# Two sets of workspaces per head and block, other PSUM banks, and another filter norm in a retention and Hyena block

### What is the reference?

```python
def hyena_filter_fft(...):
    ...
    h = h * jnp.exp(-t[:, None, None, None] * jnp.abs(decay.astype(F32))[None])
    h_fwd, h_bwd = h[:, 0], h[:, 1]
    k = jnp.concatenate([h_fwd, jnp.zeros((1, HY_ORDER, D_HY), F32), h_bwd[1:][::-1]], axis=0)
    k = k / (jnp.sum(jnp.abs(k), axis=0, keepdims=True) + FILTER_EPS)
    return jnp.fft.rfft(k, axis=0)

def step(R, qkv):          # retention, one chunk
    s = jnp.einsum('bihd,bjhd->bhij', qc, kc) * intra[None]
    o = jnp.einsum('bhij,bjhe->bihe', s, vc) + jnp.einsum('bihd,bhde->bihe', qc, R) * xi[None, :, :, None]
    R = R * chunk_decay[None, :, None, None] + jnp.einsum('bjhd,bjhe->bhde', kc * zeta[None, :, :, None], vc)
    return R, o
```

### Which lines change?

The retention workspaces (QT, KT, Vh, R, on, yr and so on) are allocated twice, and head h uses set h % 2. The Hyena workspaces are allocated twice in the prompt passes and once in the sample pass. The score matmul uses bank 2 (sample) or 5 (prompt) where it alternated between 0 and 1. The filter's matmul and the Nyquist matmul move from bank 4 to 7, the filter's transform from banks 2 and 3 to 7 and 6. The sum of absolute values is no longer made by a matmul in each time tile: it is added up in hsum, and one f32 matmul with ones at the end sums it over the partitions.

```diff
@@ retention
-                    QT = sb([128, Tm], BF16, ph); KT = sb([128, Tm], BF16, ph)
...
+                    def mk_ws():
+                        w_ = {}
+                        w_["QT"] = sb([128, Tm], BF16, ph); w_["KT"] = sb([128, Tm], BF16, ph)
...
+                        w_["Rf"] = [sb([128, 128], F32, ph) for _ in range(2)]
+                        w_["Rb"] = [sb([128, 128], F32, ph) for _ in range(2)]
...
+                        return w_
+
+                    WS = [mk_ws(), mk_ws()]
                     for h in range(8):
+                        w_ = WS[h % 2]
...
-                            sbk = 2 + (g_ % 2) if not sample else (g_ % 2)
-                            sbk = g_ % 2
+                            sbk = 2 if sample else 5
@@ Hyena
+                    HWS = [mk_hws()] if sample else [mk_hws(), mk_hws()]
                     for cb in range(8):
+                        w_ = HWS[cb % len(HWS)]
...
                         for tt in range(nt):
-                            S.op("pe", lambda e: e.matmul(pbank[4][:, :], h2T[:, tt * 128:(tt + 1) * 128], w3s[:], start=True, stop=True),
-                                 r=[H2B, W3B], w=PB(4))
+                            S.op("pe", lambda e: e.matmul(pbank[7][:, :], h2T[:, tt * 128:(tt + 1) * 128], w3s[:], start=True, stop=True),
+                                 r=[H2B, W3B], w=PB(7))
                             S.op("act", lambda e: e.activation(Et[:], adec[:], AF.Exp, scale=negt[:, tt:tt + 1]), r=[ADB, DB], w=[ETB])
-                            S.op("dve", lambda e: e.tensor_tensor(hts[:], pbank[4][:, :], Et[:], ALU.mult), r=PB(4) + [ETB], w=[HTB])
+                            S.op("dve", lambda e: e.tensor_tensor(hts[:], pbank[7][:, :], Et[:], ALU.mult), r=PB(7) + [ETB], w=[HTB])
                             if tt == 0:
                                 S.op("dve", lambda e: e.memset(hts[0:1, 256:512], 0.0), w=[HTB])
-                            S.op("act", lambda e: e.activation(habs[:], hts[:], AF.Abs), r=[HTB], w=[HAB])
-                            S.op("pe", lambda e: e.matmul(pbank[5][:, :], ones_b[:], habs[:], start=(tt == 0), stop=(tt == nt - 1)),
-                                 r=[CB, HAB], w=PB(5))
+                                S.op("act", lambda e: e.activation(hsum[:], hts[:], AF.Abs), r=[HTB], w=[HAB])
+                            else:
+                                S.op("act", lambda e: e.activation(habs[:], hts[:], AF.Abs), r=[HTB], w=[HAB])
+                                S.op("dve", lambda e: e.tensor_tensor(hsum[:], hsum[:], habs[:], ALU.add), r=[HAB], w=[HAB])
                             S.op("dve", lambda e: e.tensor_tensor(s_bf[:, tt, :], hts[:, 0:256], hts[:, 256:512], ALU.add), r=[HTB], w=[SDB])
                             S.op("dve", lambda e: e.tensor_tensor(d_bf[:, tt, :], hts[:, 0:256], hts[:, 256:512], ALU.subtract), r=[HTB], w=[SDB])
-                        S.op("act", lambda e: e.activation(tmpn[:], pbank[5][:, 256:512], AF.Copy), r=PB(5), w=[RNB])
-                        S.op("dve", lambda e: e.scalar_tensor_tensor(rn[:, 0:256], pbank[5][:, 0:256], FILTER_EPS, tmpn[:], ALU.add, ALU.add), r=PB(5) + [RNB], w=[RNB])
+                        S.op("dve", lambda e: e.tensor_tensor(tmpn[:], hsum[:, 0:256], hsum[:, 256:512], ALU.add), r=[HAB], w=[RNB])
+                        S.op("pe", lambda e: e.matmul(pbank[7][:, 0:256], ones_f[:], tmpn[:], start=True, stop=True), r=[CB, RNB], w=PB(7))
+                        S.op("dve", lambda e: e.tensor_scalar(rn[:, 0:256], pbank[7][:, 0:256], FILTER_EPS, None, ALU.add), r=PB(7), w=[RNB])
                         S.op("dve", lambda e: e.reciprocal(rn[:, 0:256], rn[:, 0:256]), r=[RNB], w=[RNB])
...
                         for ft in range(nt):
-                            bank = 2 + ft % 2
+                            bank = 7 - ft % 2
...
                         for tt in range(nt):
-                            S.op("pe", lambda e: e.matmul(pbank[4][0:1, 0:256], nyqc[:, tt:tt + 1], s_bf[:, tt, :], start=(tt == 0), stop=(tt == nt - 1)),
-                                 r=[DB, SDB], w=PB(4), sig=(tt == nt - 1))
+                            S.op("pe", lambda e: e.matmul(pbank[7][0:1, 0:256], nyqc[:, tt:tt + 1], s_bf[:, tt, :], start=(tt == 0), stop=(tt == nt - 1)),
+                                 r=[DB, SDB], w=PB(7), sig=(tt == nt - 1))
```

More of the change, by code:

```diff
@@ L669, in run_pass @@
-                    QFB, KFB, T1B, T2B = Buf("QTf"), Buf("KTf"), Buf("t1"), Buf("t2")
[L670 to L673, removed]
-                    for h in range(8):
+                    QFB, KFB, T1B, T2B = Buf("QTf"), Buf("KTf"), Buf("t1"), Buf("t2")
+                    def mk_ws():
+                        w_ = {}
+                        w_["QT"] = sb([128, Tm], BF16, ph); w_["KT"] = sb([128, Tm], BF16, ph)
+                        w_["Qxf"] = sb([128, Tm], BF16, ph); w_["Qxb"] = sb([128, Tm], BF16, ph)
+                        w_["Vh"] = sb([128, NT, 128], BF16, ph); w_["Gh"] = sb([128, NT, 128], BF16, ph)
+                        w_["Kzf"] = sb([128, NT, 128], BF16, ph); w_["Kzb"] = sb([128, NT, 128], BF16, ph)
+                        w_["Rf"] = [sb([128, 128], F32, ph) for _ in range(2)]
+                        w_["Rb"] = [sb([128, 128], F32, ph) for _ in range(2)]
+                        w_["Rfb"] = sb([128, NT, 128], BF16, ph); w_["Rbb"] = sb([128, NT, 128], BF16, ph)
+                        w_["Sm"] = [sb([128, 128], BF16, ph) for _ in range(2)]
+                        w_["on"] = sb([128, NT, 128], F32, ph)
+                        w_["st6"] = sb([128, NT, 6], F32, ph); w_["mv"] = sb([128, NT, 2], F32, ph); w_["rsd"] = sb([128, NT], F32, ph)
+                        w_["yr"] = sb([128, NT, 128], BF16, ph)
+                        for nm in ("QB", "KB_", "QXB", "VB_", "GB_", "KZB", "RFbB", "RBbB", "ONB", "STB", "YRtB"):
+                            w_[nm] = Buf(nm)
+                        w_["RFB"] = [Buf("Rf0"), Buf("Rf1")]; w_["RBB"] = [Buf("Rb0"), Buf("Rb1")]
+                        w_["SMB"] = [Buf("Sm0"), Buf("Sm1")]
+                        return w_
@@ new lines, in run_pass @@
+                    WS = [mk_ws(), mk_ws()]
+                    for h in range(8):
+                        w_ = WS[h % 2]
+                        QT, KT, Qxf, Qxb, Vh, Gh, Kzf, Kzb = (w_[k] for k in ("QT", "KT", "Qxf", "Qxb", "Vh", "Gh", "Kzf", "Kzb"))
+                        Rf, Rb, Rfb, Rbb, Sm, on, st6, mv, rsd, yr = (w_[k] for k in ("Rf", "Rb", "Rfb", "Rbb", "Sm", "on", "st6", "mv", "rsd", "yr"))
+                        QB, KB_, QXB, VB_, GB_, KZB, RFbB, RBbB, ONB, STB, YRtB = (w_[k] for k in ("QB", "KB_", "QXB", "VB_", "GB_", "KZB", "RFbB", "RBbB", "ONB", "STB", "YRtB"))
+                        RFB, RBB, SMB = w_["RFB"], w_["RBB"], w_["SMB"]
@@ L858, in run_pass @@
                     dump(f"h2T{pi}", h2T[0:64, 0:128], [H2B])
[L860 to L875, removed]
-                    for cb in range(8):
+                    def mk_hws():
+                        w_ = {}
+                        w_["w3s"] = sb([65, 512], F32, ph); w_["adec"] = sb([128, 512], F32, ph)
+                        w_["Et"] = sb([128, 512], F32, ph); w_["hts"] = sb([128, 512], F32, ph); w_["habs"] = sb([128, 512], BF16, ph)
+                        w_["hsum"] = sb([128, 512], F32, ph)
+                        w_["s_bf"] = sb([128, nt, 256], BF16, ph); w_["d_bf"] = sb([128, nt, 256], BF16, ph)
+                        w_["rn"] = sb([128, 512], F32, ph); w_["tmpn"] = sb([128, 256], F32, ph)
+                        w_["Ksp"] = sb([128, nt, 512], BF16, ph); w_["Knyq"] = sb([1, 256], F32, ph)
+                        w_["raw"] = sb([128, Tm], F32, ph)
+                        w_["x1c"] = sb([128, Tm], BF16, ph); w_["x2c"] = sb([128, Tm], BF16, ph); w_["uu"] = sb([128, Tm], F32, ph)
+                        w_["u_bf"] = sb([128, Tm], BF16, ph)
+                        w_["u_tm"] = sb([128, NT, 128], BF16, ph)
+                        w_["ta"] = sb([128, 512], F32, ph); w_["tb_"] = sb([128, 512], F32, ph)
+                        w_["Yre"] = sb([128, nt, 128], BF16, ph); w_["Yim"] = sb([128, nt, 128], BF16, ph); w_["Ynq"] = sb([1, 128], BF16, ph)
+                        w_["yT"] = sb([128, Tm], BF16, ph)
+                        for nm in ("W3B", "ADB", "ETB", "HTB", "HAB", "SDB", "RNB", "KSB", "RAWB", "X1B", "X2B", "UB", "UBB", "UTB", "TAB", "TBB", "YB", "YTB"):
+                            w_[nm] = Buf(nm)
+                        return w_
@@ new lines, in run_pass @@
+                    HWS = [mk_hws()] if sample else [mk_hws(), mk_hws()]
+                    for cb in range(8):
+                        w_ = HWS[cb % len(HWS)]
+                        w3s, adec, Et, hts, habs, s_bf, d_bf, rn, tmpn, Ksp, Knyq, raw = (w_[k] for k in ("w3s", "adec", "Et", "hts", "habs", "s_bf", "d_bf", "rn", "tmpn", "Ksp", "Knyq", "raw"))
```

(14 more changed lines are left out.)

### Where does the old version spend its time?

The page is one execution under the profiler, slowest core; times in us unless marked ns, Lnnn a source line. Parts: engine busy times, 40 slices in busy tenths (PEclk is TensorE's granted clock), DMA queues, the critical chain, the costliest instruction groups (busy, mean ns, idle before and its releaser), DMA issues.

```text
span 6881.7 us, 64714 instructions; the slowest of 8 cores (6863.5 to 6881.7 us)
## 1 busy us (share of the span) xinstructions
PE 4134.1 (60%) x21736; PEld 2182.1 (32%) x21736; DVE 2113.7 (31%) x4339; ACT 1290.9 (19%) x2427; POOL 254.7 (4%) x486
## 2 busy tenths in 40 slices
PE   2624455376667656575343556949943435595998
PEld 1212222144344433452221223424422212242443
DVE  0023333233333321330212443145222234422451
ACT  1022222111111111210221121122112211112221
POOL 0000000000000000000000000000000000000000
PEclk8557777678778778798676667969976666687999
DMA  5942110200000038697121113838842211165686
GB/s 99 173 104 38 25 25 10 52 12 12 12 14 18 13 75 152 111 171 143 43 53 29 37 35 67 149 77 152 145 114 49 39 38 35 33 122 105 123 148 134
DMA packets 93942, 513.93 MB, mean 75 GB/s; under 512 B 13491, under 2 KB 22645, under 8 KB 39342
## 3 DMA queue, kind: packets, MB, share of 16 engines
q0 software_dynamic: 69072, 452.51, 37.8%
q1 hardware_dynamic: 24546, 57.30, 2.4%
HBM read 947.56 MB, written 14.68 MB: 140 GB/s over the span
## 4 chain that ended last, share of the span: by engine, by line
PE 50%; DVE 16%; DMA 15%; ACT 9%; issue 8%; DVEq 1%; SPq 0%; ACTq 0%; POOLq 0%; POOL 0%
PE pb L1128 10%; PE pb L1154 5%; PE pb L1054 4%; PE pb L706 4%; PE pb L683 4%; PE pb L924 3%; DMA ring<-wada 3%; PE pb L881 2%; DVE t L584 2%; DMA ring<-wup 2%; PE pb L1059 2%; PE pb L976 2%; PE pb L947 2%; DMA stout<-t 2%; PE pb L1078 1%
## 5 line engine op out<-in xcount | busy, mean ns | idle before, releaser
L1128 PE MATMUL pb<-t,ring 128*128 128x512 bf16 (+1 forms) x4224 | 798.6, 352 | 76.0 <-DMA ring<-wup 41.5
L1128 PEld LDWEIGHTS pb<-t,ring 128*128 128x128 bf16 x4224 | 423.0, 101 | 450.9 <-issue 91.2
L1154 PE MATMUL pb<-ring,t 128*128 128x512 bf16 (+1 forms) x1936 | 428.4, 382 | 23.0 <-DMA ring<-wdn 12.4
L579 PE MATMUL pb<-t 128*128 128x128 bf16 (+1 forms) x480 | 53.3, 299 | 519.0 <-ACT t L574 519.0
L924 PE MATMUL pb<-t,ring 128*128 128x512 bf16 x1536 | 346.0, 387 | 0.0
L706 PE MATMUL pb<-ring,t 128*128 128x256 bf16 x2048 | 264.3, 286 | 110.9 <-ACT t L711 110.9
L1054 PE MATMUL pb<-t,ring 128*128 128x512 bf16 (+1 forms) x1536 | 306.1, 362 | 38.7 <-DMA ring<-wmg 38.7
L593 DVE SCALAR_TENSOR_TENSOR t<-pb,t 128x510 f32<-128x510 f32 (+1 forms) x264 | 174.4, 661 | 413.3 <-ACT t L590 413.3
L590 ACT ACTIVATE t<-pb,t 128x512 f32<-128x512 f32 (+1 forms) x264 | 163.0, 617 | 648.8 <-PE pb L1128 648.8
L683 PE MATMUL pb<-t,ring 128*128 128x512 bf16 x1024 | 270.8, 428 | 22.4 <-DVE t L584 14.5
L1154 PEld LDWEIGHTS pb<-ring,t 128*128 128x128 bf16 (+1 forms) x1936 | 184.2, 97 | 267.0 <-issue 51.1
(11 more groups left out here) (211 smaller groups left out, 5579.9 us busy)
## 6 DMA issues: line engine op xcount, KB each, us to landing
ring<-wup POOLq DMA_DIRECT2D x132, 1024.0 KB, 9.6
ring<-wdn POOLq DMA_DIRECT2D x60, 1024.0 KB, 11.6
ring<-wada POOLq DMA_DIRECT2D x48, 1024.0 KB, 20.2
ring<-wmg POOLq DMA_DIRECT2D x48, 1024.0 KB, 10.3
ring<-wqk POOLq DMA_DIRECT2D x24, 1024.0 KB, 8.2
ring<-wvg POOLq DMA_DIRECT2D x24, 1024.0 KB, 8.7
ring<-whyA POOLq DMA_DIRECT2D x24, 1024.0 KB, 8.5
ring<-wmb POOLq DMA_DIRECT2D x48, 512.0 KB, 9.6
```

Of the source, the lines that this page charges most:

```text
L1128: S.op("pe", lambda e: e.matmul(pbank[bank][:, 0:Tw], wu[:, kc, i_ * 128:(i_ + 1) * 128], h2[:, kc, :], start=(kc == 0), stop=(kc == 15)), ...
L1154: S.op("pe", lambda e: e.matmul(pbank[base + ti][0:rr, :], actT[:, j, r0:r0 + rr], wd[:, jj, :], start=(j == 0), stop=last), r=[ACB, wb], ...
```

### How fast was the old version?

| what | value |
|---|---|
| time, median of 3 | 7007.38 us (6877.15 to 7324.91) |
| the profiled execution's own time | 6883.17 us |
| its span, slowest core | 6881.7 us |
| spans of the 8 cores | 6863.5 to 6881.7 us |
| mean granted TensorE clock | 0.759 to 0.762 of full speed |
| busy: TensorE matmul, VectorE, ScalarE | 60%, 31%, 19% |
| L881, the filter's matmul, 65x512 f32, in two halves | 192 halves, mean 1072 ns |

### Did it help?

The kernel now needs 0.64% more time.

The kernel after takes 6927.54 us (median of 10 runs, 6914.92 to 7293.1), the kernel before 7041.97 us (median of 10, 6876.47 to 7324.91). The ratio is 1.0064, with a 95% interval of 1.0049 to 1.0079: on some 6,878 us, 44 us slower (34 to 54).

What follows compares the result with a forecast made beforehand. The prediction took chains of short dependent steps handed between TensorE, VectorE and ScalarE, not buffers, as the bound. It summed 86 + 21 - 58 - 6 to about +43 us on 6,880 us: 6,930 us, range 6,870 to 7,070 us.

Steps and rivals of the forecast that it cites:

- the eps add: End of the filter loop: an add of 0.4 us, counted because bank 7 is used again, within the 3.6 us more.
- The sum's base: Whole kernel: the time before the change, 6,880 us, to which the forecast difference of about +43 us was added.
- Retention: 0 us: Retention: a second workspace or another bank for the scores lets nothing start earlier, 0 us.
- The shorter step: Filter loop: a step falls from 4.21 to about 3.4 us, giving back 58 us over sample and prompt blocks.
- The end of the loop: Filter, after the last product: about 5.6 us where it was 2.04, 3.6 more in 24 blocks, 86 us.
- The Nyquist matmul waits for the reciprocal: Prompt blocks: the Nyquist matmul on bank 7 waits for reciprocal and scaling, 1.3 us in 16 blocks, 21 us.
- The block's start off bank 4: Prompt blocks: they start 0.4 us earlier off bank 4, a gain of 6 us.

### Why was the prediction right in its sum and wrong in its parts?

**The main cause.** The kernel is 44 us slower because, in the Hyena filter, bank 7 holds the filter matmul, the new norm, a transform tile and the Nyquist matmul one after the other, so TensorE, which works in order, waits for VectorE to empty it. With the new norm alone, in a bank of its own, the kernel was 20 us faster than before; with bank 7 shared it is 40 to 44 us slower. The traces of the two put those 60 us in three places: 18.0 us ahead of the transforms, waiting for the eps add; 20.0 us ahead of the Nyquist matmul, waiting for the reciprocal and the scaling; and 23.0 us (366.6 for 343.6) in the projections behind, of which more start at 1.2 GHz because TensorE had idled. Together 61.0 us; smaller differences of either sign are left out. With the Nyquist matmul alone moved into a transform's bank in the kernel before, it took 64 us more.

**The time and its direction.** Forecast were +43 us on 6,880 us, so 6,930 us; measured were 44 us more and a median of 6927.54 us. But the 6,930 us stood below the printed median of before, 7007.38 us. Set against that number it reads as a gain of 1.1%, and the kernel lost 0.64%. The sum's base, 6,880 us, was the right one, and the text should have said outright that the printed median was not the base and that it forecast a loss.

**The step that failed.** The prediction laid the loss on the new norm and priced the shared bank at too little. Its terms were 86 us for a longer end of the filter loop against 58 us given back by shorter steps, +28 us. Of these, 10 us (0.4 in 24 blocks) were the eps add, which stands in TensorE's way only because of bank 7; so the norm by itself stood at about +18 us, and alone it measured -20 us. The bank stood at 31 us, this add and the Nyquist matmul's 21 us, and measured 61 us. Three sizes made this: the shorter steps gave back 83 us and not 58, the eps add's wait cost about 23 us and not 10, and the slower projections (20 us) were put at nothing without a reason. The errors cancel; that the sum came within 1 us of the measured difference is luck.

**Retention: 0 us.** Right. With the workspaces and score banks alone the kernel took 2 us more, within what is measured. The reason given, that TensorE's last operation of a head depends on the others, is read from the program and was not tested by itself. The R memset's wait for the store went from 113.0 to 115.0 us: it is between the sequences of one head, in one workspace.

**The shorter step: 0.8 us given back at each of 72 joints between products, 58 us.** Too small. On core 3 the seven steps of a sample filter took 29.9 us before and 22.3 us after, the one step of a prompt filter 4.56 and 3.15 us: 61 us in 8 blocks and 23 us in 16, together 83 us. There are two reasons. A usual step fell to about 3.18 us and not to 3.4: the absolute values start 0.79 us behind the product (1466.98 to 1467.77) for 0.89 in the sum, and the sum had a gap of 0.1 us behind the add, where the next instruction starts 0.08 us before the add ends (it starts at 1468.50 and lasts 0.69 us, the next starts at 1469.11). And a block's first step was 4.55 us long before, not 4.21, and has no add after.

**The end of the loop: 3.6 us more in 24 blocks, 86 us.** Its size was right (5.50 for 2.04 us is 3.46), its cause only in part. Of the 3.46 us, about 0.95 are the shared bank, 23 us in 24 blocks: in the kernel after the transform starts 1.94 us after the norm's matmul (1474.07 to 1476.01), with the norm in its own bank 0.99 us after it (3940.34 to 3941.33). What is left, about 60 us, less the 83 us of the steps is -23 us, beside the -20 us that the norm alone measured. The prediction had this wait inside its sum, as the eps add (0.4 us), "since bank 7 is used again", but not apart from the norm's own cost.

**The Nyquist matmul waits for the reciprocal: 1.3 us in 16 blocks, 21 us.** Right, 20.0 us. Without the new norm ahead of it the same wait is 41.7 us, since TensorE then comes to it earlier. So the +53 us of the Hyena banks alone and the -20 us of the norm alone don't add up to the +44 us measured: with both, the Nyquist matmul waits 22 us less, but the norm's matmul now stands in bank 7, and the transform waits 18.0 us for it, which it does in neither part alone.

**The block's start off bank 4: 6 us gained.** The wait of 10.3 us for bank 4 is gone, but the first product then waits for ScalarE's decay, so that it comes 2.7 us behind the filter matmul's start for 2.2. The size stays open: the two kernels that moved all Hyena banks and the Nyquist matmul alone took 53 and 64 us more than before, but on different chips and with other differences.

**The missing term.** The projections were taken as unchanged. In a prompt block they took 12.4 us for 11.2, about 20 us in all. A run with filler shows the clock as the cause: with useless matmuls in the places where TensorE waited, the granted clock at their start was 1.00 where it was 0.50, they took 10.5 us, and the kernel was 6 us faster than before, where the kernel after is 40 to 44 us slower. The omitted loss (20 us) and the too small gain of the steps (25 us) nearly cancel, so the sum came out right by luck.

### What carries over to other kernels?

Choose a PSUM bank by who empties it last and when: a matmul that only needs data already there should not stand in a bank whose content waits for a long VectorE chain, since TensorE works in order and everything behind it waits too. Price a wait on TensorE with what follows it: here 38 us of new waits came with 23 us of slower matmuls behind them. A second set of workspaces was worth nothing here; that this is so wherever the last operation of one round depends on all the others is an argument that no run tested.

### What did the runs show that I had not expected?

Useless work made the kernel faster: 240 filler matmuls of 128x512 took the kernel after from 40 to 44 us above before to 6 us below it (the two were measured on different chips, each beside the kernel before).

The clock's state at the start of the projections depends on small things. In the kernel after with its Nyquist matmul put back in bank 4, TensorE idles 0.75 us between the norm's matmul and the transforms and not behind them: the projections of a prompt block took 12.0 us on average. In the kernel before with the new norm alone there is no such gap: 11.1 us. In the kernel after, durations alternate between about 11.8 and 13.0 us from one block to the next.
